# The second norm's reciprocal root moved to the gate's quarters and to the down sum, and activation blocks made during the output slots

**Trace summary.** The page is one execution under the profiler, slowest core; times in us unless marked ns, Lnnn a source line. Parts: engine busy times, 40 slices in busy tenths (PEclk is TensorE's granted clock), DMA queues, the critical chain, the costliest instruction groups (busy, mean ns, idle before and its releaser), DMA issues.

```text
span 3067.5 us, 58077 instructions
## 1 busy us (share of the span) xinstructions
PE 2943.2 (96%) x23629; PEld 2771.1 (90%) x23629; DVE 1726.5 (56%) x2255; ACT 924.0 (30%) x1306; POOL 369.9 (12%) x153
## 2 busy tenths in 40 slices
PE   7999999999999998999799999999999999999998
PEld 5998479999867776999799999999999999999997
DVE  4566359689644444114877777777777743333234
ACT  4222212111144444112433333333333331112122
POOL 4333323333200000332000000000000000000000
PEclk8999999999999999999899999999999999999999
DMA  6322223333399999532223233332323263434322
GB/s 212 82 68 69 84 77 105 102 101 87 99 325 385 389 374 342 179 97 75 83 98 126 97 109 106 102 114 96 125 97 117 97 197 101 119 91 119 90 82 84
DMA packets 399866, 421.92 MB, mean 138 GB/s; under 512 B 12008, under 2 KB 351321, under 8 KB 397201
## 3 DMA queue, kind: packets, MB, share of 16 engines
q1 hardware_dynamic: 385221, 407.89, 40.8%
q10 hardware_dynamic: 12436, 7.62, 0.8%
q0 software_dynamic: 2048, 4.20, 0.5%
HBM read 384.83 MB, written 35.06 MB: 137 GB/s over the span
## 4 chain that ended last, share of the span: by engine, by line
PE 80%; DVE 3%; ACT 2%; issue 1%; DMA 1%; SPq 0%; DVEq 0%; ACTq 0%
PE PS L1247 31%; PE PS L811 20%; PE PS L1275 18%; PE PS L1071 3%; PE PS L1098 2%; PE PS L1132 2%; ACT kT L1462 1%; PE PS L1092 1%; PE PS L1059 1%; PE PS L1038 1%; DVE MC L2184 0%; PE PS L1112 0%; PE PS L1156 0%; DVE X L2159 0%; DVE xn L1757 0%
## 5 line engine op out<-in xcount | busy, mean ns | idle before, releaser
L1247 PE MATMUL PS<-MC,hl 128*128 128x288 f32 x7392 | 991.1, 296 | 23.1 <-DVE MC L2184 10.1
L1247 PEld LDWEIGHTS PS<-MC,hl 128*128 128x128 f32 x7392 | 989.7, 190 | 24.4 <-issue 14.7
L1275 PE MATMUL PS<-GHL,w2hl 128*128 128x288 f32 x4224 | 564.4, 296 | 3.6 <-DVE GHL L2256 3.6
L1275 PEld LDWEIGHTS PS<-GHL,w2hl 128*128 128x128 f32 x4224 | 563.3, 189 | 4.5 <-DVE GHL L2256 4.5
L811 PE MATMUL PS<-HH,wh 128*128 128x288 f32 (+1 forms) x2112 | 463.7, 301 | 15.2 <-DVE HL L1767 4.5
L811 PE MATMUL PS<-HH,wl 128*128 128x288 f32 (+1 forms) x2112 | 455.1, 297 | 0.0
L811 PE MATMUL PS<-HL,wh 128*128 128x288 f32 (+1 forms) x2112 | 454.9, 297 | 0.0
L1573 ACT ACTIVATE hl<-fraw 128x1024 fp32r<-128x1024 f32 x264 | 280.0, 1061 | 483.5 <-PE PS L1247 350.9
L2085 DVE TENSOR_TENSOR hl<-fraw,hl 128x1024 fp32r<-128x1024 f32 x264 | 330.7, 1253 | 124.7 <-ACT hl L1573 120.6
L729 POOL TENSOR_TENSOR wl<-raw,wh 128x2048 fp32r<-128x2048 f32 x66 | 304.1, 4608 | 615.2 <-ACT wh L1301 601.0
L811 PEld LDWEIGHTS PS<-HH,wh 128*128 128x128 f32 (+1 forms) x2112 | 340.4, 189 | 26.2 <-issue 9.7
(11 more groups left out here) (199 smaller groups left out, 2285.1 us busy)
## 6 DMA issues: line engine op xcount, KB each, us to landing
kpage<-in_cache_k SPq DMA_DIRECT2D x128, 512.0 KB, 6.4
vpage<-in_cache_v SPq DMA_DIRECT2D x128, 512.0 KB, 6.0
raw<-in_w_in SPq DMA_DIRECT2D x50, 1024.0 KB, 5.5
fraw<-in_w_gate SPq DMA_DIRECT2D x22, 2048.0 KB, 8.0
fraw<-in_w_up SPq DMA_DIRECT2D x22, 2048.0 KB, 8.0
w2raw<-in_w_down SPq DMA_DIRECT2D x64, 704.0 KB, 4.8
raw<-in_w_out SPq DMA_DIRECT2D x16, 1024.0 KB, 5.8
h_keep<-sg SPq DMA_DIRECT2D x22, 576.0 KB, 2.8
```

Source lines behind the costliest of these rows:

```text
L1247: last = nc.tensor.matmul(out, weights[:, w, k * P:(k + 1) * P], MC[i][:, h, k, :], start=(i in (0, 1, 3, 4) and k == 0 and w + h == 0), s ...
L1275: last = nc.tensor.matmul(pair(t)[:, n, :], w2hl[t % 2][:, w, f * P:(f + 1) * P], GHL[q % 2][:, h, f, n * HALF:(n + 1) * HALF], start=(f = ...
```

**Old kernel.**

| what | before |
|---|---|
| median of 3 runs | 3068.86 us (3067.49 to 3069.86) |
| the profiled execution: its time, its span | 3069.16 us, 3067.5 us |
| PE busy (TensorE matmul) | 2943.2 us (96%) |
| DVE busy (VectorE) | 1726.5 us (56%) |
| ACT busy (ScalarE) | 924.0 us (30%) |
| POOL busy (GpSimd) | 369.9 us (12%) |
| mean granted TensorE clock | 0.983 |
| PE, gate and up units (L1247), 7392 matmuls: busy, idle before them | 991.1 us, 23.1 us |
| PE, down projection (L1275), 4224 matmuls: busy, idle before them | 564.4 us, 3.6 us |

**Computes.**

```python
def rmsnorm(x, g):
    y = x * lax.rsqrt(jnp.mean(x * x, axis=-1, keepdims=True) + EPS)
    return y * g

def block(x, ...):
    h = rmsnorm(x, g_mix)
    ...
    x = x + jnp.concatenate([y_pool, y_attn], axis=-1) @ w_out       # D_MODEL 2048
    h2 = rmsnorm(x, g_ffn)
    x = x + (jax.nn.silu(h2 @ w_gate) * (h2 @ w_up)) @ w_down        # D_FF 5632
    return x, k, v, ki, pool_state
```

**Change tried.** The gain alone is applied to each residual block as it comes out of its slot (`gained`, on ScalarE, in the 16 slots), from a two-deep buffer `xsum`; the reciprocal root, one value per token, is left out of the activation blocks. It multiplies the gate's four quarters ahead of silu (`times_rstd`, VectorE), and the down projection's whole sum at its last quarter, where the kept residual is added too. Some activation blocks are made within the output slots: B11 and T2 take the places of the operands' first halves once the last slot is past them (`half_done`). The lows of B11, B21 and B22 are made by GpSimd, those of T2, T3, T1 and T4 by VectorE; before, GpSimd made only B11's. The column sums of the squares are placed behind the first product of unit 0, the spreading of the root behind the third.

```diff
+LOWS_DVE = (T2, T3, T1, T4)
+LOWS_POOL = (B11, B21, B22)
...
# SyncE
-                sp.dma_start(x_keep[:, 4 * g * NT:(4 * g + 4) * NT],
-                             X2[:, 4 * g:4 * g + 4, :, :].rearrange("p k a n -> p (k a n)")).then_inc(x2_kept, 16)
+            def keep_x(o):
+                sp.wait_ge(psum_read, G_OUT + o + 1)
+                sp.dma_start(x_keep[:, o * NT:(o + 1) * NT], xsum[:, o % 2, :]).then_inc(x2_kept[o % 2], 16)
...
-            sp.wait_ge(mc_low, 4 * (PRODUCTS - 1))
+            sp.wait_ge(mc_low, 4 * (LOWS_DVE.index(T1) + 1))
+            sp.wait_ge(mc_first, 8)
             sp.dma_start(fraw[1][:, :, :], f_columns(1, 0)).then_inc(raw_in[1], 16)
...
# GpSimd
-            for g in range(4):
-                pool.wait_ge(mc_high, g + 1)
-                pool.wait_ge(xn_ready, KT + 2 * g + 2)
+            for c in LOWS_POOL:
+                for g in range(4):
+                    pool.wait_ge(mc_high, HIGHS[c] + g + 1)
...
# TensorE
-            pe.wait_ge(psum_read, G_FF)
-            column_sums(1)
-            spread_rstd(1)
+            mm(S_FF - 2, G_FF - 2, 1, banks=0)
+            mm(S_FF - 1, G_FF - 1, 0, banks=1, half=half_done)
...
                         if i == 0 and uu % 2:
-                            pe.wait_ge(sg_ready, pp * 8 + (4 * (uu // 2) + 1))
+                            pe.wait_ge(c11_copied, pp * 2 + (uu // 2 + 1))
...
+                    if first and i == 1:
+                        column_sums(1)
+                    if first and i == 3:
+                        spread_rstd(1)
...
# ScalarE
+                if is_number(pp, 0) and uu == 1 and i == 0:
+                    act.wait_ge(mc_low, 4 * len(LOWS_DVE))
+                    act.wait_ge(mc_first, 4 * len(LOWS_POOL))
...
+            def take_c11(pp, uu):
+                act.wait_ge(prod_done, pp * (BODY * PRODUCTS) + (PRODUCTS * uu + 3))
...
+                nc.scalar.activation(sg[:, 0, 0, :], PS[:, BANK[2], 0:HALF], ACT.Copy).then_inc(c11_copied, 1)
...
             def gate(pp, uu, m, t):
+                n = {(0, 0): 1, (1, 1): 2, (1, 0): 3, (0, 1): 4}[m, t]
+                act.wait_ge(g_scaled, pp * 8 + (4 * (uu // 2) + n))
+                nc.scalar.activation(sg[:, m, t, :], sg[:, m, t, :], ACT.Silu).then_inc(sg_ready, 1)
+
+            def gained(f):
+                act.wait_ge(x_back[f // 4], 16)
+                nc.scalar.activation(X2[:, f, :, :].rearrange("p a n -> p (a n)"), xsum[:, f % 2, :], ACT.Copy,
+                                     scale=gains[:, 1, f:f + 1]).then_inc(xn_ready, 1)
...
+            for g in range(4):
+                moving_high(B11, g)
+            for g in range(3):
+                moving_high(T2, g)
+            act.wait_ge(psum_read, G_FF)
+            gained(KT - 1)
+            square(1, KT - 1)
+            moving_high(T2, 3)
+            for g in range(4):
+                moving_high(B21, g)
             first_product(0, 0)
+            for g in range(4):
+                moving_high(T3, g)
             weight_high(0, 0, 4)
+            root(1)
             for g in range(4):
                 moving_high(T1, g)
             weight_high(0, 0, 5)
+            take_c11(0, 0)
             for g in range(4):
                 moving_high(T4, g)
             gate(0, 0, 0, 0)
...
# VectorE
+            def times_rstd(pp, uu, m, t):
...
+                v.tensor_tensor(sg[:, m, t, :], c, rstd[:, t * HALF:(t + 1) * HALF], ALU.mult).then_inc(g_scaled, 1)
...
-            for o in range(KT):
-                v.tensor_tensor(X2[:, o, :, :], X2[:, o, :, :], pair(G_OUT + o), ALU.add).then_inc(psum_read, 1)
+            for o in range(KT - 1):
+                residual(o)
                 if o:
                     add_square(1, o - 1)
+                if o in (9, 11, 13):
+                    moving_sum(T3, (o - 9) // 2)
...
+            add_square(1, KT - 2)
+            for g in range(3):
+                moving_sum(T2, g)
+            moving_low(T2, 0)
+            residual(KT - 1)
+            moving_low(T2, 1)
+            moving_low(T2, 2)
+            moving_sum(T3, 3)
+            moving_sum(T2, 3)
             add_square(1, KT - 1)
+            moving_low(T2, 3)
+            weight_low(0, 0, 3)
+            for g in range(4):
+                moving_low(T3, g)
             norm(1)
-
-            for f in range(KT):
-                ...
-                v.scalar_tensor_tensor(out=x, in0=x, scalar=gains[:, 1, f:f + 1], in1=rstd, op0=ALU.mult, op1=ALU.mult
-                                       ).then_inc(xn_ready, 1)
...
-            for c in (T3, T2):
-                for g in range(4):
-                    moving_sum(c, g)
-            for c in (T2, B21, T3):
-                for g in range(4):
-                    moving_low(c, g)
             weight_low(0, 0, 4)
             for c in (T4, T1):
                 for g in range(4):
                     moving_sum(c, g)
             for g in range(4):
                 moving_low(T1, g)
             take_u2(0, 0)
             take_u3(0, 0)
+            weight_low(0, 0, 5)
             for g in range(4):
                 moving_low(T4, g)
-            weight_low(0, 0, 5)
-            for g in range(4):
-                moving_low(B22, g)
+            times_rstd(0, 0, 0, 0)
             take_c22(0, 0)
+            times_rstd(0, 0, 1, 1)
...
# unit(pp, uu) of VectorE
+                of_was = times_rstd if uu % 2 else times_gate
...
-                if uu % 2 == 0:
-                    times_gate(*was, 1, 1)
+                    of_was(*was, 1, 1)
...
-                if uu % 2:
-                    times_gate(pp, uu, 0, 0)
+                (times_gate if uu % 2 else times_rstd)(pp, uu, 0, 0)
...
# the down projection, VectorE
-                v.tensor_tensor(halves(X3[:, o, :]), halves(X3[:, o, :]), pair(t), ALU.add).then_inc(down_read, 1)
+                if q == 0:
+                    v.tensor_copy(halves(X3[:, o, :]), pair(t)).then_inc(down_read, 1)
+                elif q < NQ - 1:
+                    v.tensor_tensor(halves(X3[:, o, :]), halves(X3[:, o, :]), pair(t), ALU.add).then_inc(down_read, 1)
+                else:
+                    link(v.tensor_tensor(halves(X3[:, o, :]), halves(X3[:, o, :]), pair(t), ALU.add))
+                    link(v.tensor_tensor(X3[:, o, :], X3[:, o, :], rstd, ALU.mult))
+                    if o % 4 == 0:
+                        dve.wait_ge(x_back[o // 4], 32)
+                    v.tensor_tensor(X3[:, o, :], X3[:, o, :], xback[:, o, :], ALU.add).then_inc(down_read, 1)
```

More of the change, by code:

```diff
@@ L88 @@
 B11, T2, B21, T3, T1, T4, B22 = range(PRODUCTS)
+LOWS_DVE = (T2, T3, T1, T4)
+LOWS_POOL = (B11, B21, B22)
+HIGHS = {B11: 0, T2: 4, B21: 8, T3: 12, T1: 16, T4: 20, B22: 24}
+PLACE = (0, 2, 1, 3, 4, 5, 6)
 BANK = (0, 1, 0, 2, 3, 2, 3)
@@ L287, in build @@
         in_f = Place(OFF_A)
-        MC = [in_f(f"MC{c}", [P, 2, HALF_K, HALF], F32R) for c in range(PRODUCTS)]
+        placed = [in_f(f"MC{c}", [P, 2, HALF_K, HALF], F32R) for c in range(PRODUCTS)]
+        MC = [placed[PLACE[c]] for c in range(PRODUCTS)]
+        xsum = at("xsum", OFF_C, [P, 2, NT])
+        assert OFF_C + 2 * NT * 4 <= in_f.offset
         ff_from = in_f.offset
@@ L316, in build @@
         X3 = at("X3", x2_at, [P, KT, NT])
+        xback = at("xback", OFF_A, [P, KT, NT])
         hraw = [hraw_a[:, 0, :], hraw_a[:, 1, :], hraw_b[:, 0, :], hraw_b[:, 1, :]]
@@ L345, in weight_of, with made_at @@
                     raw_block(j, 1, 1), raw_block(j, 1, 0))[i]
+        def made_at(c, g):
+            return {T3: (1, 2, 3, 7), T2: (4, 5, 6, 8), T4: (9, 10, 11, 12), T1: (13, 14, 15, 16)}[c][g]
         def blocked(half):
@@ L431, in build @@
         out_read = sem("out_read")
-        x2_kept, ff_in = sem("x2_kept"), sem("ff_in")
+        x2_kept, ff_in = [sem(f"x2_kept{i}") for i in range(2)], sem("ff_in")
         mc_high, mc_first, mc_low, mc_made = sem("mc_high"), sem("mc_first"), sem("mc_low"), sem("mc_made")
+        half_done, g_scaled, c11_copied = sem("half_done"), sem("g_scaled"), sem("c11_copied")
         sum_ready, f_high, f_low, prod_done = sem("sum_ready"), sem("f_high"), sem("f_low"), sem("prod_done")
@@ L643, in f_columns @@
                 return w[:, :, p * (2 * P):(p + 1) * (2 * P)] if isinstance(p, int) else w[:, :, bass.ds(p * (2 * P), 2 * P)]
[L645 to L648, removed]
-                sp.dma_start(x_keep[:, 4 * g * NT:(4 * g + 4) * NT],
-                             X2[:, 4 * g:4 * g + 4, :, :].rearrange("p k a n -> p (k a n)")).then_inc(x2_kept, 16)
+            def keep_x(o):
+                sp.wait_ge(psum_read, G_OUT + o + 1)
+                sp.dma_start(x_keep[:, o * NT:(o + 1) * NT], xsum[:, o % 2, :]).then_inc(x2_kept[o % 2], 16)
             sp.dma_start(fraw[0][:, :, :], f_columns(0, 0)).then_inc(ff_in, 16)
+            for o in range(2):
+                keep_x(o)
             for o in range(5, KT):
                 slot(S_OUT + o, (S_OUT + o) % 2, columns(wout_v, o * P))
```

(147 more changed lines are left out.)

49 lines of the change are left out of this document (10 added, 39 removed).

**Estimate beforehand.** The passage from the last output slot to the second feed-forward unit was taken as the bound: minus 19.5 us there, nothing for the added unit work, plus 1.5 at the end; 3068.9 - 18 = 3051 us, range 3044 to 3060.

**After the run.** The edit cost 1.6% of the run time.

The kernel takes 3119.16 us after the change (median of 4, 3118.14 to 3120.64) against 3069.26 us before: 1.0162 times as long, 95% interval 1.0149 to 1.0175. It is 50 us slower, where 18 us less were forecast.

What follows compares the result with a forecast made beforehand.

Steps and rivals of the forecast that it cites:

- The step that failed: Steady units: four small VectorE operations per pair and one ScalarE copy added; VectorE busy 13.73 us in 20, counted as nothing.
- The way to the other side: In each of 44 units, added scalings waiting across VectorE and ScalarE hold TensorE 1 us: 3095 us; slower: 0.04.
- The gain: From the last output slot to unit 1: norm off this path, unit 1 starts at 43 not 62.7, minus 19.5 us.
- The terms in between: After the last slot's end: GpSimd's second lows until 11, root and spread 16, T1's lows 26, GpSimd's third set 39 us.
- The load of unit 1's weights: Before unit 1: the second weights' load, issued about 25 us earlier, lands inside the chain behind the last slot.
- The end: Behind the last down sum: a multiplication and a further addition, plus 1.5 us.

**Why the prediction was wrong.**

**The main cause.** The kernel is 50 us slower because the copy of the gate's first quarter (C11) out of PSUM was placed one position too early in ScalarE's instruction order, ahead of the sixth weight high of each gate unit but the first. (A unit has seven products; ScalarE makes the high part and VectorE the low part of the weights of each.) With that copy alone moved behind the sixth high, and every added multiplication kept, the kernel took 3051.2 us, 0.9951 times the kernel before, where the change as made took 3119.2 us. So 68 us hang on the place of one instruction of 0.41 us.

**How it costs.** The copy waits for the unit's third product; the high behind it needs only the second. ScalarE stands 5.08 us, and the high comes 3.6 us later than before, counted from the end of that product. The gate's first quarter then goes from ScalarE to VectorE, to be scaled, and back, before the seventh high may start. From the end of the third product to the start of `take_u3`, which TensorE needs before its sixth product, one gate unit shows: 3.7 us before the change, 4.6 us with the copy moved, 5.65 us with only the wait added to the kernel before, 6.3 us with the silu moved out of the hand-over, 7.9 us after the change. TensorE's wait in them is 0, 0, about 0.2 (none is listed, but the 21 pairs took 4.7 us longer), 0.6 and 2.2 us: the limit lies at about 5.6 us, near to two products of 3.2 us less the 0.45 us of u3 itself. (All are counted from the start of the ScalarE instruction that the third product released.) Neither part costs much alone: the late high, put by itself into the kernel before, added 4 us, and with the copy moved the hand-over stood in the chain and cost nothing. The Trainium skill, "PSUM — Partial Sum Buffer", Engine vs sequencer instructions, says that the queues of ScalarE, VectorE and GpSimd are strictly first in, first out; the traces agree: ScalarE stood 5.08 us in front of the copy, and for the last 3.3 us of them the high behind it could have run, as it did in the kernel before.

**The step that failed: "four small VectorE operations per pair of units and one ScalarE copy; the steady stage has 13.73 us of VectorE in 20, so I count nothing."** A share of busy time says whether the work fits, not whether it is on time. It did fit: with three of the four multiplications left out the kernel still took 3120.1 us, and with all of them and the copy moved the units took 959.8 us, 0.9 less than before (where unit 1 began with 6.4 us at a granted clock of 0.66). What had to be read was the semaphore that the copy waits for against that of the instruction behind it, and the slack of u3: in the kernel before, u3 started 3.7 us after the third product's end, and two products last 6.4 us. The term set at nothing measured 67.8 us: the 43 units behind unit 0 took 1028.5 us instead of 960.7.

**The clock, not in the prediction.** Of the 68 us only 45.3 are the waits, 21 of up to 2.2 us. Some 18 us are matmuls at the lower granted clock, which was 0.57 in the 4 us behind one of the waits: the 336 matmuls between two waits took about 46.35 us in 11 of the 20 whole stretches, against 44.83 in the others, and the 216 behind the last wait took 30.4 us, against 28.9 in the kernel with the silu moved. The last 4 us are about 0.2 us for each pair beside the listed wait, as in the kernel before with the wait alone. Waits of 0.6 us left the clock whole, 21 times of 21. The Trainium skill, "TensorE: Matmul & The Clock Gate", What's actually happening, puts the lower level at 1.2 GHz, half of the upper one; the trace agrees, with 7 and 11 matmuls in the two stretches of 2 us behind a wait and 17 or 18 in those that follow.

**The way to the other side.** It was named as scalings that wait for each other across VectorE and ScalarE and hold TensorE by 1 us in each of 44 units, 44 us in all, for 3095 us. The kind was right in part, the object and the price were not: it is the first quarter's copy that waits for TensorE, in the gate units alone, and with the hand-over and the clock it costs 3.2 us per pair. "Slower" was given 4%, and the order on ScalarE was not read.

**The gain: right in kind, about 1 us too high.** Unit 1 was to start 43 us behind the last slot's end instead of 62.7, 19.5 us earlier (the two figures differ by 19.7), because the scaled copies leave the path and the first blocks are made in the last slot. It started 18.5 us earlier. Counted from the last slot's end it began at 44.3 us, and at 44.3 to 44.4 in three variants of the changed kernel, one of them with the copy moved, so the copy's place has no part in it. The terms in between came up to 4 us late: the root's spread ended at 19 us (16), T1's lows at 28 (26), GpSimd's second set of lows at 15 (11) and its third at 42 (39). GpSimd's sets were taken at the old 5.78 us and took 7.6 and 7.5 us beside VectorE. The load of unit 1's weights was issued at 1474.1 instead of 1497.0, 23 us earlier (25), and was waited for no more.

**The end: right, a little low.** The two operations behind the last down sum were to add 1.5 us, and added 1.58. The part from the down projection on is 2.2 us longer. TensorE stood 3.96 us instead of 2.38 ahead of the column sums that follow, and its ten small matmuls took 2.17 us at a granted clock of 0.50 instead of 1.26 us at 1.00.

**The range.** 3044 to 3060 would have held the kernel with the copy moved, at 3051.2, and 3051 was the predicted time itself. That it agrees so closely is in part luck: in the profile of that kernel the passage to unit 1 gained 18.4 us instead of 19.5, the part ahead of it ran 1.1 us shorter, the units gave 0.9 us where nothing was forecast, and the end cost 2.4 us instead of 1.5. Yet the change that was measured contains the misplaced copy, and its 68 us are part of the result, so the forecast of a gain was wrong.

**What to carry to other kernels.**

For every instruction put into the stream of an engine that has idle time, compare what it waits for with what the instruction behind it waits for: if the new one waits longer, all that follows inherits its wait, however short it is itself, so it belongs behind everything that could run earlier. Then follow the chain to the instruction that the bottleneck engine waits for and compare its delay with its slack in the timeline, here about 2 us. A wait of TensorE that recurs can cost clock too: here 21 waits of 45 us in all brought some 18 us at the lower clock.

**What the runs showed of the hardware.**

VectorE and GpSimd slow each other. VectorE's four T3 lows took 6.17 us beside GpSimd's lows of B21, and its four T1 lows, of the same shape, 2.75 us with GpSimd idle; a weight low of the same unit took 2.42 instead of 1.22 us. GpSimd's lows took 1.40 to 2.41 us each, and a nearly constant 1.42 us in the kernel before, where VectorE read one operand from PSUM beside them. The Trainium skill, "SBUF — State Buffer", SBUF: two separate sides, says that a VectorE operation with two SBUF inputs and a GpSimd operation that reads SBUF lock a port pair, that the one that starts first holds it for its whole instruction, and that the other is blocked meanwhile. These rows agree, and so does a low of unit 0 that VectorE began at 1482.84: it took its usual 1.23 us, and the GpSimd low that began 0.10 us behind it took 2.40. On the four T3 lows alone the slowing is 3.4 us.

The granted clock fell behind some of the waits of 2.1 to 2.2 us and not behind others: behind the first three, and from there on behind every second. All ten of 2.19 or 2.20 us were followed by it, and of the eleven of 2.12 or 2.13 us the first two. What decides it was not tried.
